# Two last convolution tiles in another order: gates and linears first, then both z products, the last one in pieces

### What is the reference?

```python
def conv_mixer(h, buf, w_in, dw_w, dw_b, ln_g, ln_b, w_out):
    a, gl, z = jnp.split(h @ w_in, 3, axis=-1)
    v = a * jax.nn.sigmoid(gl)
    vp = jnp.concatenate([buf.astype(v.dtype), v], axis=1)
    c = lax.conv_general_dilated(vp, dw_w[:, None, :].astype(vp.dtype), window_strides=(1,), padding="VALID",
                                 dimension_numbers=("NWC", "WIO", "NWC"), feature_group_count=D_CONV) + dw_b
    c = jax.nn.silu(layer_norm(c, ln_g, ln_b))
    y = (c * jax.nn.silu(z)) @ w_out
    return y, vp[:, -CONV_STATE:]
```

### Which lines change?

Tile 14 and tile 15 are taken together on TensorE: gate and linear of 14, gate and linear of 15, the strips of 14, z of 14. VectorE forms the values of tile 15 in the middle of the near taps of tile 14. The strips of tile 15 go into PSUM bank 1 and no longer wait for the far taps of tile 14. The z product of tile 15 has weights of its own (high and low halves in other memory) and is done in pieces: contraction steps 0 to 2 after the strips, steps 3 to 7 between the sums of squares. VectorE copies that z out of PSUM after centring, and ScalarE applies its Silu in place at the fifth step of the gating loop. Some buffers move (the first output weights, mean and rstd), and the loads of the output weights and the reload of the input wait on other events. `...` stands for left-out lines.

```diff
+        zlast_h = at("zlast_h", [P, KT, P], s, F32R)
+        zlast_l = at("zlast_l", [P, KT, P], s + KT * P * 4, F32R)
...
-                if n < 3:
-                    sp.wait_ge(z_done, CT)
+                if n == 0:
+                    sp.wait_ge(lin_done, CT)
+                    sp.wait_ge(g_in, 16 * NCG * CT)
+                elif n == 1:
+                    sp.wait_ge(z_done, CT - 1)
+                elif n == 2:
+                    sp.wait_ge(wAl_ready, 3 * CT)
...
-            def add_taps(c, diags):
+            def add_taps(c, diags, bank=6):
                 pe.wait_ge(diag_ready, c + 1)
                 pe.wait_ge(g_in, 16 * NCG * (c + 1))
-                if reaches(c, 1):
+                if reaches(c, 1) and bank == 6:
                     pe.wait_ge(kept_step, BSTEPS * c)
                 for q, d in enumerate(diags):
                     for j in range(NCG):
-                        mm = nc.tensor.matmul(ps[32 * j:32 * j + 32, 6], d[:, j, :], G[:, j, NSH * q:NSH * q + NP_],
+                        mm = nc.tensor.matmul(ps[32 * j:32 * j + 32, bank], d[:, j, :], G[:, j, NSH * q:NSH * q + NP_],
                                               start=(q == 0), stop=(q == len(diags) - 1))
...
+            def last_tiles():
+
+                a, b = CT - 2, CT - 1
+                pe.wait_ge(sig_ready, a)
+                project(a, 0, 0, 0, gate_done)
+                add_taps(a - 1, [diag[:, 1, q] for q in range(PTAPS // NSH)])
+                pe.wait_ge(v_ready, 2 * a)
+                project(a, 0, 1, 1, lin_done)
+                pe.wait_ge(sig_ready, b)
+                project(b, 1, 0, 0, gate_done)
+                pe.wait_ge(v_ready, 2 * b)
+                project(b, 1, 1, 1, lin_done)
+                add_taps(a, [diag[:, 0, q] for q in range(PTAPS // NSH)])
+                pe.wait_ge(z_kept, a)
+                project(a, 0, 2, 2, z_done)
+
+            def z_last(ks):
+
+                for k in ks:
+                    mm = split_product(halves(1), zlast_h[:, k, :], zlast_l[:, k, :], Hh[:, k, :], Xl[:, k, :],
+                                       k == 0, k == KT - 1)
+                return mm
+
+            def add_squares(cs):
+
+                for c in cs:
+                    pe.wait_ge(squared, KT + c + 1)
+                    add_up(0, sqc[:, c % 4], c == 0, c == CT - 1).then_inc(sq_summed, 1)
+
             first_tile()
-            for c in range(1, CT):
+            for c in range(1, CT - 2):
                 tile(c, c % 2)
+            last_tiles()
             pe.wait_ge(sig_ready, CT)
-            for c in range(9):
+            for c in range(6):
                 add_to_mean(c)
-            add_taps(CT - 1, [diag_last[:, q] for q in range(PTAPS_LAST // NSH)])
-            for c in range(9, CT):
+            add_taps(CT - 1, [diag_last[:, q] for q in range(PTAPS_LAST // NSH)], 1)
+            for c in range(6, CT - 2):
                 add_to_mean(c)
-
-
-            pe.wait_ge(z_kept, CT)
+            pe.wait_ge(wAl_ready, 3 * CT)
+            pe.wait_ge(v_ready, 2 * CT)
+            pe.wait_ge(taps_done, CT)
+            z_last(range(0, 3))
+            for c in range(CT - 2, CT):
+                add_to_mean(c)
+
+
+            pe.wait_ge(z_kept, CT - 1)
             pe.wait_ge(mean_ready, 1)
             spread(4, mean4).then_inc(mean_ready, 1)
 
-            pe.wait_ge(sig_ready, CT)
-            pe.wait_ge(v_ready, 2 * CT)
-            for c in range(CT):
-                pe.wait_ge(squared, KT + c + 1)
-                add_up(0, sqc[:, c % 4], c == 0, c == CT - 1).then_inc(sq_summed, 1)
+            z_last(range(3, 5))
+            add_squares(range(0, 2))
+            z_last(range(5, 6))
+            add_squares(range(2, 4))
+            z_last(range(6, 7))
+            add_squares(range(4, 6))
+            z_last(range(7, KT)).then_inc(z_done, 1)
+            add_squares(range(6, CT))
+            pe.wait_ge(z_kept, CT)
             pe.wait_ge(rstd_kept, 2)
             spread(0, rstd4).then_inc(rstd_ready, 1)
...
+            def keep_z(c):
+
+                act.wait_ge(z_done, c + 1)
+                nc.scalar.activation(Z1[:, c, 0:NP_].rearrange("p (b t) -> p b t", b=2), prompt_of(2), ACT.Silu)
...
+                    nc.scalar.activation(zlast_h[:], ringA[:, 1, 2], ACT.Copy).then_inc(wAh_ready, 1)
                 act.wait_ge(v_ready, 2 * c + 2)
-                act.wait_ge(tap_set, c + 1)
...
+            keep_z(CT - 2)
...
+                if c == 4:
+                    act.wait_ge(z_kept, CT)
+                    nc.scalar.activation(Z1[:, CT - 1, :], Z1[:, CT - 1, :], ACT.Silu)
...
-            tile(CT - 2, 0)
-            tile(CT - 1, 1, TAPS - PTAPS_LAST)
+            set_taps(CT - 2, 0)
+            values(CT - 2, 0)
+            join(CT - 2)
+            convolve(CT - 2, 0, range(1, 9), ATAPS - 1)
+            values(CT - 1, 1)
+            convolve(CT - 2, 0, range(9, ATAPS), ATAPS - 1)
+            join(CT - 1)
+            convolve(CT - 1, 1, range(1, TAPS - PTAPS_LAST), TAPS - PTAPS_LAST - 1)
             dve.wait_ge(near_step, ASTEPS * (CT - 1) + TAPS - PTAPS_LAST - 1)
             dve.wait_ge(taps_done, CT)
-            nc.vector.tensor_tensor(C[:, CT - 1, 0:NP_], acc[:], ps[:, 6], ALU.add).then_inc(kept_step, 1)
+            nc.vector.tensor_tensor(C[:, CT - 1, 0:NP_], acc[:], ps[:, 1], ALU.add).then_inc(kept_step, 1)
...
+            dve.wait_ge(z_done, CT)
+            nc.vector.tensor_copy(Z1[:, CT - 1, 0:NP_].rearrange("p (b t) -> p b t", b=2), prompt_of(1))
+            nc.vector.tensor_copy(Z1[:, CT - 1, NP_:T], sample_of(1)).then_inc(z_kept, 1)
...
+            pool.wait_ge(wAh_ready, 3 * CT)
+            nc.gpsimd.tensor_tensor(zlast_l[:], ringA[:, 1, 2], zlast_h[:].bitcast(F32), ALU.subtract).then_inc(wAl_ready, 1)
```

More of the change, by code:

```diff
@@ L73, in kept_steps_to, with is_last @@
     return BSTEPS * c + 1 if isinstance(c, int) and c == CT - 1 else BSTEPS * (c + 1)
+def is_last(c):
+    return isinstance(c, int) and c == CT - 1
 def reaches(i, n):
@@ L131, in build @@
         SMX = s
-        mean4 = at("mean4", [P, Q], NR)
-        rstd4 = at("rstd4", [P, Q], NR + ROW)
+        mean4 = at("mean4", [P, Q], NR + ROW + 32)
+        rstd4 = at("rstd4", [P, Q], NR + ROW + 32 + Q * 4)
         sq = at("sq", [P, 2, T], NR + 2 * ROW)
@@ L154, in build @@
                at("mid2", [P, NP_], W1R + 3 * KT * P * 4 + NP_ * 4)]
+        zlast_h = at("zlast_h", [P, KT, P], s, F32R)
+        zlast_l = at("zlast_l", [P, KT, P], s + KT * P * 4, F32R)
         wrep = at("wrep", [P, NCG, CT, 32], s); s += NCG * CT * 32 * 4
+        WC2 = s
         istack = at("istack", [P, 32], s); s += 128
@@ L164, in build @@
         ringCl = at("ringCl", [P, 3, CT, P], RINGA, F32R)
-        ringCh = [at(f"ringCh{i}", [P, CT, P], o, F32R) for i, o in enumerate((HR, W1R, W1R + CT * P * 4))]
+        ringCh = [at(f"ringCh{i}", [P, CT, P], o, F32R) for i, o in enumerate((W1R + CT * P * 4, W1R, WC2))]
         s = VSR = RINGA + 2 * 3 * KT * P * 4
@@ L514, in _ @@
                 if n == 2:
-                    sp.dma_start(X[:], io["x"]).then_inc(x_again, 16)
                     sp.wait_ge(tail_kept, CT)
@@ L519, in _ @@
                     sp.dma_start(io["conv_s"], VS[:]).then_inc(store_s, 16)
+                    sp.wait_ge(z_done, CT)
+                    sp.dma_start(X[:], io["x"]).then_inc(x_again, 16)
             for name, tile in (("slopes", slopes), ("dist", dist), ("pe", pe_in), ("w2", W2), ("headsel", headsel), ("rowsel", rowsel)):
@@ L1153, in _ @@
             act.wait_ge(consts_in, 48)
+            def keep_z(c):
+                act.wait_ge(z_done, c + 1)
+                nc.scalar.activation(Z1[:, c, 0:NP_].rearrange("p (b t) -> p b t", b=2), prompt_of(2), ACT.Silu)
+                nc.scalar.activation(Z1[:, c, NP_:T], sample_of(2), ACT.Silu).then_inc(z_kept, 1)
             def tile(c, par, next_turn):
@@ L1174, in tile @@
                         act.dma_start(G[:, j, 0:width], windows(src, width)).then_inc(g_in, 16)
+                    act.wait_ge(diag_ready, CT)
+                    nc.scalar.activation(zlast_h[:], ringA[:, 1, 2], ACT.Copy).then_inc(wAh_ready, 1)
                 act.wait_ge(v_ready, 2 * c + 2)
-                act.wait_ge(tap_set, c + 1)
+                if not is_last(c):
+                    act.wait_ge(tap_set, c + 1)
                 if reaches(c, 1):
                     act.wait_ge(near_step, ASTEPS * c)
-                nc.scalar.activation(ps[:, 7], VP[:, par, 0:NP_], ACT.Identity, scale=tapc[:, par, 0:1],
-                                     bias=tapc[:, par, TAPS:TAPS + 1]).then_inc(near_set, 1)
+                w = taps[:, c] if is_last(c) else tapc[:, par]
+                nc.scalar.activation(ps[:, 7], VP[:, par, 0:NP_], ACT.Identity, scale=w[:, 0:1],
+                                     bias=w[:, TAPS:TAPS + 1]).then_inc(near_set, 1)
                 if next_turn is not None:
@@ L1189, in tile @@
```

(48 more changed lines are left out.)

### Where does the old version spend its time?

One profiled execution on the slowest core, in us unless ns is written; L12 is line 12 of the kernel. 1 busy time (PEld: TensorE's weight loads), 2 busy tenths in 40 slices (PEclk: granted clock), 3 DMA queues, 4 the chain that ended last, 5 costly groups with the idle time before them and its releaser, 6 DMA issues.

```text
span 949.7 us, 19704 instructions
## 1 busy us (share of the span) xinstructions
PE 892.5 (94%) x7438; PEld 765.5 (81%) x7438; DVE 633.9 (67%) x1490; ACT 430.8 (45%) x826; POOL 403.0 (42%) x376
## 2 busy tenths in 40 slices
PE   4999999999999977999999999999979999998995
PEld 2999999999999826999989967999966666663575
DVE  4699999999999859531264032336479999975523
ACT  5544545455545268422232111124437888872312
POOL 2598888788878768302011000510054332201320
PEclk9999999999999987999999999999988999999998
DMA  9333553355435370226046400722137000315002
GB/s 373 110 121 114 149 179 115 112 143 176 125 112 133 109 293 1 89 90 227 1 162 175 108 0 2 271 87 72 47 108 258 2 2 2 111 44 225 1 1 95
DMA packets 43026, 107.88 MB, mean 114 GB/s; under 512 B 20675, under 2 KB 21731, under 8 KB 38531
## 3 DMA queue, kind: packets, MB, share of 16 engines
q1 hardware_dynamic: 42658, 106.20, 34.1%
q10 hardware_dynamic: 288, 0.54, 0.2%
HBM read 81.87 MB, written 12.17 MB: 99 GB/s over the span
## 4 chain that ended last, share of the span: by engine, by line
PE 85%; DVE 6%; POOL 3%; issue 2%; ACT 2%; DMA 1%; ACTq 0%; DVEq 0%; SPq 0%
PE ps L626 58%; PE ps L947 4%; PE ps L926 4%; PE ps L1042 3%; POOL C L1954 3%; PE ps L823 3%; PE ps L649 2%; PE ps L917 2%; PE ps L918 2%; DVE C L1505 1%; PE ps L887 1%; PE ps L755 1%; PE ps L595 1%; PE ps L819 1%; PE ps L940 1%
## 5 line engine op out<-in xcount | busy, mean ns | idle before, releaser
L1448 DVE SCALAR_TENSOR_TENSOR ps<-VP,tapc,ps 128x512 f32<-128x512 f32 x245 | 184.5, 753 | 9.0 <-ACT ps L1179 3.9
L626 PE MATMUL ps<-Hh,ringAh 128*128 128x256 f32 (+1 forms) x768 | 161.2, 291 | 4.8 <-DVE Xl L1426 4.7
L626 PE MATMUL ps<-Hh,ringAl 128*128 128x256 f32 (+1 forms) x768 | 159.4, 289 | 0.0
L626 PE MATMUL ps<-Xl,ringAh 128*128 128x256 f32 (+1 forms) x768 | 158.3, 287 | 0.0
L1909 POOL TENSOR_TENSOR ringAl<-ringA,ringAh 128x1024 fp32r<-128x1024 f32 x48 | 114.6, 2402 | 59.8 <-ACT ringAh L1145 52.5
L626 PEld LDWEIGHTS ps<-Hh,ringAh 128*128 128x128 f32 x768 | 123.3, 189 | 17.8 <-issue 17.8
L626 PEld LDWEIGHTS ps<-Xl,ringAh 128*128 128x128 f32 x768 | 124.1, 189 | 0.0
L626 PEld LDWEIGHTS ps<-Hh,ringAl 128*128 128x128 f32 x768 | 123.2, 189 | 0.0
L1145 ACT ACTIVATE ringAh<-ringA 128x1024 fp32r<-128x1024 f32 x48 | 50.7, 1062 | 61.2 <-PE ps L626 58.5
L626 PE MATMUL ps<-Hh,ringEh 128*128 128x256 f32 x352 | 74.4, 293 | 2.1 <-ACT ringEh L1246 2.1
L626 PE MATMUL ps<-Hh,ringEl 128*128 128x256 f32 x352 | 73.2, 290 | 0.0
(11 more groups left out here) (283 smaller groups left out, 2013.1 us busy)
## 6 DMA issues: line engine op xcount, KB each, us to landing
ringA<-in_w_a SPq DMA_DIRECT2D x16, 1536.0 KB, 6.8
G<-VP SPq DMA_DIRECT2D x60, 256.0 KB, 4.8
ringE<-in_w_f SPq DMA_DIRECT2D x24, 512.0 KB, 3.6
ringC<-in_w_c SPq DMA_DIRECT2D x8, 1024.0 KB, 5.1
cache_cmp<-in_cache_cmp SPq DMA_DIRECT2D x32, 128.0 KB, 2.9
cache_sel<-in_cache_sel SPq DMA_DIRECT2D x16, 256.0 KB, 3.0
cache_win<-in_cache_win SPq DMA_DIRECT2D x1, 4096.0 KB, 15.5
out_win_s<-in_win_state SPq DMA_DIRECT2D x1, 4032.0 KB, 16.8
```

Source lines behind the costliest of these rows:

```text
L626: mm = nc.tensor.matmul(dst, w, x[:, cols], start=begins, stop=ends)
L1448: nc.vector.scalar_tensor_tensor(acc[:] if k == last else ps[:, 7], src, w, ps[:, 7], ALU.mult, ALU.add).then_inc(near_step, 1)
```

### How long did it take before?

| | before |
|---|---|
| median of 3 runs | 952.01 us (950.16 to 954.43) |
| profiled execution, its own time | 951.83 us |
| span in the profile | 949.7 us |
| TensorE matmul busy | 892.5 us, 94% of the span |
| VectorE busy | 633.9 us, 67% |
| ScalarE busy | 430.8 us, 45% |
| GpSimd busy | 403.0 us, 42% |
| mean granted TensorE clock | 0.979 of full speed |

### What did the forecast say?

TensorE bounds up to the last z product, then a chain of waits through GpSimd's gating; a 4.20 us wait delayed that tail. Means 8.0 us earlier, less 0.7 us frictions, gave about 7.3 us: 944.7 us, range 942.0 to 950.0.

### Did it help?

The kernel now needs 0.97% less time.

| | before | after |
|---|---|---|
| median | 950.43 us (947.13 to 954.43, 12 runs) | 942.53 us (937.32 to 946.45, 12 runs) |
| ratio of times | | 0.9903, 95% interval 0.9884 to 0.9922 |
| profiled execution, its own time | 951.83 us | 938.93 us |
| span in the profile | 949.7 us | 937.1 us |

The change made the kernel faster by 0.78 to 1.16%, which is 7.4 to 11.0 us of 950.43 us; the two medians differ by 7.9 us. (The median of before is over all its runs; the first three alone gave 952.01 us.)

The account below looks back on a forecast made before the run.

Parts of the forecast that it names:

- The sum up to the means: TensorE up to the means: loses the 4.20 us wait and 6.05 us of z, regains 2.27 us; means end 8.0 us earlier.
- The 0.7 us taken off for frictions: Whole kernel: 0.7 us subtracted from the expected gain for small frictions, leaving about 7.3 us gained.
- VectorE would follow: Tile 15's values come about 7 us earlier, VectorE's join starts where it did, and its taps end near 332.7.
- z would fit under centring even if the clock halved its rate: Centring, 10.20 us paced by VectorE: the other 3.8 us of z fit even if the granted clock, 0.77, halves their rate.
- the strongest way to end slower: From the strips on, small pieces drop TensorE's clock, doubling strips (+7.05) and z (+6.05): about 957.5 us; slower 0.06.
- ScalarE's added Silu would have slack beside the gating: Gating: ScalarE's added Silu has slack beside GpSimd's 27.88 us of gating.
- The gain would be passed on whole to the end: After the means to the kernel's end: the about 7.3 us gained arrives there whole.

Follow-up runs that it names:

- run 32: Not a follow-up run but a verb and a count: TensorE had run 32 small matmuls, 64 rows by 32 columns, for 2.50 us.

### Why the prediction had the mechanism right and the size too small

The prediction said 944.7 us, 7.3 us less than the 952.01 us then known, within 942 to 950 us. Measured were 942.53 us as the median and a ratio of 0.9903, which is 9.2 us of 950.43 us. Direction and mechanism held; one term, the time of the strips, was mis-sized, one was taken off that did not exist, and the starting value lay 1.6 us above the median of all runs of before.

- **Main cause, measured.** TensorE no longer stands idle until VectorE's last far taps are done, runs the strips of tile 15 faster because it did not idle, and does five of the eight steps of the last z under centring, where it had idle time. From the start of tile 14's linear product to the point where the mean is spread over the partitions the trace takes 46.94 us before and 37.43 us after, 9.5 us less. Four terms make it up: the wait of 4.20 us ahead of the last strips is gone; 3.6 us less of z stand on the path (before 48 matmuls in about 6.0 us, after 18 in 2.44); the strips take 5.15 instead of 7.05 us; the sums for the means take 0.2 us more. With the own bank alone the stretch took 41.30 us; with everything but the pieces, 41.18 us; with own bank and pieces in the old order, 44.89 us; with order and pieces in the shared bank, 47.77 us. The gain is the bank's 5.6 us and, on top, 3.75 us for z under centring, which paid only with the new order.
- **The sum up to the means, the step that failed.** The prediction took 4.20 us of wait and 6.05 minus 2.27 us of z off TensorE's path, so that the means would end 8.0 us earlier. This sum kept the strips at 7.05 us, their duration after a wait, although it took that wait away. In the trace of before they ran at a granted clock of 0.76, after 4.20 us in which TensorE did nothing; after the change, at 1.00. With the wait merely filled by other matmuls, in the same bank and under the same loads, they took 5.36 us. So 1.7 of the missing 1.9 us are the clock's; where the other 0.2 us come from stays open.
- **The 0.7 us taken off for frictions: none showed.** From the spread of the mean to the first gating product it took 16.34 us before and 16.20 after. The pieces of z were done at 339.9 us, 3.6 us before ScalarE began the last square, and the copy of z (0.68 and 0.18 us) was over at 344.20 us, before the last sum of squares ended at 344.74.
- **VectorE would follow: values of tile 15 about 7 us earlier, join of tile 14 where it was, its end near 332.7 us.** Held: the values came 7.2 us earlier against the start of the stretch, the join began 26.1 us after that start in both kernels, and the last far tap ended at 330.69 us, which is 332.4 on the scale of before (its start was 1.7 us later).
- **z would fit under centring even if the clock halved its rate.** It fitted, and its rate was not halved: in the 10.20 us of centring the granted clock was 0.83 before, 0.83 with the last z undivided ahead of it, and 1.00 with the pieces of z between the squares. What was called the strongest way to end slower, that small pieces bring TensorE to the lower clock, came out the other way round: the pieces filled the gaps in which the clock had fallen. The price set on that way, 957.5 us, was too high as well: 7.05 and 6.05 us on top of 944.7 are 957.8, the 7.05 us had already been taken at a clock of 0.76, and only three eighths of z stood on the path.
- **ScalarE's added Silu would have slack beside the gating.** Held: gating took 27.88 us before and 27.87 after.
- **The gain would be passed on whole to the end.** Within the scatter: everything behind the gating took 561.5 us before and 560.3 after, but between 559.5 and 565.4 us in the profiles of the five variants, which compute the same there.

### What carries over to other kernels?

When a wait is removed ahead of TensorE, price the work behind it at the rate that it has without the wait: read the granted clock of that work, not only its duration, since an idle stretch costs itself and then again in what follows it. Work that is moved into gaps of an engine is worth its time only if the engine has other work where it stood: here the pieces of z earned 3.75 us with tile 14's z standing between tile 15's values and its strips. In the old order they earned nothing: TensorE then waited 5.96 us for the copies of the strips, and the stretch took 44.89 us, against 41.30 us with the own bank alone. And where single executions scatter by more than the change is worth, compare the stretch that the change touches, between two points that both traces have.

### What was not expected of the hardware?

TensorE's clock can fall while the engine is busy without a break that the profile shows. In the stage that computes the attention projections, far behind the change, four of the seven profiles show a lower granted clock with the same products to compute (with the bank alone, in the old order, with the wait filled and with the shared bank: 0.89 over 30 us), and three do not (before, after, and with z undivided: 1.00). The busy times of TensorE and the others and the granted clock in 4 us stretches, first with the bank alone, then in the kernel after:

```profile
633.69:641.69 8.00, 8.00 (x79) 7.85 (x77) 4.55 (x21) 2.35 (x2) 0.00 (x0) 1.00 0.33 88
641.69:645.69 4.00, 4.00 (x23) 3.96 (x22) 2.59 (x5) 0.99 (x2) 0.00 (x0) 0.59 0.22 90
...
653.69:657.69 4.00, 4.00 (x25) 4.00 (x25) 2.19 (x5) 1.74 (x3) 0.00 (x0) 0.70 0.00 0
```

```profile
628.81:636.81 8.00, 8.00 (x79) 7.85 (x78) 4.47 (x21) 2.32 (x2) 0.00 (x0) 1.00 0.33 106
636.81:640.81 4.00, 4.00 (x33) 3.96 (x33) 2.86 (x5) 1.27 (x2) 0.00 (x0) 1.00 0.13 54
```

TensorE is busy for 4.00 of 4.00 us in both, yet it gets through 23 matmuls in the one and 33 in the other. TensorE's timeline with the bank alone shows what it did just before:

```profile
639.76 2.50 PE L887 MATMUL ps<-kcp,QT 64*128 64x32 f32 x32
642.19 0.62 PE L626 MATMUL ps<-Hh,ringEh 128*128 128x256 f32 x2
```

It had run 32 small matmuls, 64 rows by 32 columns, for 2.50 us; so it had in the kernel after, without a fall. Everything behind the gating took 564.9 to 565.4 us in the four profiles with the fall and 559.5 to 561.5 us in the three without. The 12 runs after spread from 937.32 to 946.45 us, as wide as what the change earned, and their mean granted clock goes with their time: 0.986 in the two fastest, 0.973 to 0.975 in the three slowest. No run shows in which stage those executions lost clock, so how much of their spread comes from this one is not shown. Why it falls in one execution and not in the next was not tried.
